# One head's matmuls in the delta rule's step loop, grouped by direction instead of by kind

## What was changed

The change rewrites the order in which PE issues the matmuls of a head's block. Before, they stand by kind: `kd` of both directions, `qd` of both, `eT` of both. After, they stand by direction: `kd`, `qd`, `eT` of direction 0, and then the same three of direction 1. The matmuls, their operands, their places in PSUM and the semaphores are the same, and the signal is still given by the last one.

```diff
-                        def values(d):
+                        for d in range(2):
                             c, t, r = rows_of(n, d)
-                            return t, r, hd.vn[r, d] if n else hd.u[r, t, d], hd.bank[1][r, d * P:(d + 1) * P]
-                        if n < steps - 1:
-                            for d in range(2):
-                                t, r, v, o = values(d)
+                            v = hd.vn[r, d] if n else hd.u[r, t, d]
+                            if n < steps - 1:
                                 T.matmul(hd.at(2 + d, 0), hd.kd[r, t, d], v, start=True, stop=True)
-                        if n:
-                            for d in range(2):
-                                t, r, v, o = values(d)
+                            o = hd.bank[1][r, d * P:(d + 1) * P]
+                            if n:
                                 T.matmul(o, hd.qd[:, t, d, r], hd.s[:, d], start=True, stop=False)
-                        for d in range(2):
-                            t, r, v, o = values(d)
                             last = T.matmul(o, hd.eT[r, t, d, r], v, start=n == 0, stop=True)
                         last.then_inc(dn_so, 1)
```

## The program it belongs to

```python
def step(s, inp):
    qd, kd, uc, wc, qkc, gl = inp
    v_new = uc - jnp.einsum("bhck,bhkv->bhcv", wc, s)
    o = jnp.einsum("bhck,bhkv->bhcv", qd, s) + jnp.einsum("bhij,bhjv->bhiv", qkc, v_new)
    s = s * gl[..., None, None] + jnp.einsum("bhck,bhcv->bhkv", kd, v_new)
    return s, o
```

## Where the time went without the edit

| | us |
|---|---|
| median of 3 runs | 3178.54 |
| lowest and highest run | 3173.62 and 3184.77 |
| the profiled execution's own time | 3178.54 |
| span of its trace | 3176.5 |
| PE busy (share of the span) | 3069.7 (97%) |
| DVE busy | 1995.9 (63%) |
| ACT busy | 1400.2 (44%) |
| POOL busy | 307.2 (10%) |

### Profiler output for the unedited kernel

One profiled execution on the slowest core, in us unless ns is written; L12 is line 12 of the kernel. 1 busy time (PEld: TensorE's weight loads), 2 busy tenths in 40 slices (PEclk: granted clock), 3 DMA queues, 4 the chain that ended last, 5 costly groups with the idle time before them and its releaser, 6 DMA issues.

```text
span 3176.5 us, 43264 instructions
## 1 busy us (share of the span) xinstructions
PE 3069.7 (97%) x14671; PEld 2529.3 (80%) x14671; DVE 1995.9 (63%) x2655; ACT 1400.2 (44%) x1756; POOL 307.2 (10%) x301
## 2 busy tenths in 40 slices
PE   8999999999999999999999898899999999999997
PEld 7877678887888888878788776678878788888886
DVE  6756766656677766776586656545455566566665
ACT  5444444454444444445444421244445444444443
POOL 0005940000000000000000443400000000000000
PEclk9999999999999999999999987799999999999999
DMA  6554333456555655544554300145555555655553
GB/s 219 178 183 152 129 126 124 134 191 206 185 179 187 198 190 185 185 165 167 191 173 164 106 1 0 33 138 192 192 175 184 178 191 179 198 190 186 190 186 132
DMA packets 142087, 513.19 MB, mean 162 GB/s; under 512 B 16128, under 2 KB 16896, under 8 KB 141504
## 3 DMA queue, kind: packets, MB, share of 16 engines
q1 hardware_dynamic: 140416, 504.25, 48.3%
q0 software_dynamic: 1168, 7.32, 0.6%
q10 hardware_dynamic: 432, 0.66, 0.1%
HBM read 510.06 MB, written 2.10 MB: 161 GB/s over the span
## 4 chain that ended last, share of the span: by engine, by line
PE 70%; issue 24%; POOL 3%; DVE 2%; DMA 1%; ACT 1%; DVEq 0%; POOLq 0%; SPq 0%; ACTq 0%
PE bank L1868 19%; PE bank L1870 19%; PE bank L1869 19%; PE bank L2257 1%; PE bank L2263 1%; PE bank L1965 1%; PE bank L2269 1%; PE bank L1892 1%; PE bank L2306 1%; PE bank L2315 1%; PE bank L2303 0%; PE bank L2118 0%; PE bank L2092 0%; POOL xs L546 0%; PE bank L2161 0%
## 5 line engine op out<-in xcount | busy, mean ns | idle before, releaser
L1170 DVE TENSOR_TENSOR w_lo<-w_raw,w_hi 128x1024 fp32r<-128x1024 f32 x952 | 1178.6, 1249 | 871.2 <-ACT w_hi L699 870.8
L699 ACT CAST w_hi<-w_raw 128x1024 fp32r<-128x1024 f32 x952 | 999.2, 1052 | 1355.6 <-PE bank L1870 1311.6
L1868 PE MATMUL bank<-w_hi,a_hi 128*128 128x512 f32 x2816 | 1116.8, 397 | 10.5 <-DVE w_lo L1170 6.1
L1870 PE MATMUL bank<-w_hi,a_lo 128*128 128x512 f32 x2816 | 1099.8, 391 | 0.0
L1869 PE MATMUL bank<-w_lo,a_hi 128*128 128x512 f32 x2816 | 1099.2, 390 | 0.0
L1868 PEld LDWEIGHTS bank<-w_hi,a_hi 128*128 128x128 f32 x2816 | 530.8, 188 | 125.7 <-issue 12.5
L1870 PEld LDWEIGHTS bank<-w_hi,a_lo 128*128 128x128 f32 x2816 | 530.3, 188 | 112.5
L1869 PEld LDWEIGHTS bank<-w_lo,a_hi 128*128 128x128 f32 x2816 | 530.9, 189 | 110.8 <-issue 3.9
L509 POOL TENSOR_TENSOR rstd<-rstd,neg_half 128x2 f32<-128x2 f32 x7 | 5.5, 783 | 2165.0 <-DVE rstd L1199 2165.0
L1868 PE MATMUL bank<-w_hi,m_hi 128*128 128x512 f32 x512 | 200.3, 391 | 5.1 <-DVE m_lo L1815 5.1
L1869 PE MATMUL bank<-w_lo,m_hi 128*128 128x512 f32 x512 | 200.0, 391 | 0.0
(11 more groups left out here) (430 smaller groups left out, 2649.7 us busy)
## 6 DMA issues: line engine op xcount, KB each, us to landing
w_raw<-weights SPq DMA_DIRECT2D x952, 512.0 KB, 4.2
gain<-gains POOLq DMA_DIRECT2D x3, 1024.0 KB, 5.6
h<-x_tok SPq DMA_DIRECT2D x4, 512.0 KB, 10.3
w_proj_sb<-w_proj POOLq DMA_DIRECT2D x1, 2048.0 KB, 10.4
out<-xn_m SPq DMA_DIRECT2D x4, 512.0 KB, 3.5
level_sb<-c_level POOLq DMA_DIRECT2D x1, 768.0 KB, 5.3
dft_t_sb<-c_dft_t ACTq DMA_DIRECT2D x1, 512.0 KB, 3.7
w_raw<-w_dt SPq DMA_DIRECT2D x1, 256.0 KB, 11.2
```

Of the source, the lines that this page charges most:

```text
L699: nc.scalar.copy(w_hi[:, s, :], w_raw[:, s, :]).then_inc(hi_ready, 1)
L1170: V.tensor_tensor(w_lo[:, s, :], w_raw[:, s, :], w_hi[:, s, :].bitcast(F32), ALU.subtract).then_inc(lo_ready, 1)
L1868: T.matmul(psum[t][:], left_hi[:, ts], wh, start=first, stop=False)
L1870: last = T.matmul(psum[t][:], left_lo[:, ts], wh, start=False, stop=final)
```

## Timing with the edit

| | before | after |
|---|---|---|
| median (lowest to highest), us | 3178.94 (3173.62 to 3184.77), 4 runs | 3227.70 (3226.74 to 3228.21), 4 runs |
| span of the profiled execution | 3176.5 | 3226.4 |
| PE busy | 3069.7 | 3122.7 |
| DVE busy | 1995.9 | 1994.7 |

A forecast was written before the change was run, and what follows sets the result against it. PE, busy for 97% of the span, was taken as the bound. Steps of 1.65, 7.88 and 2.48 gave 12.0 us a turn, 48.0 for 4 turns; 3178.5 + 48 = 3226.5, stated as 3226, range 3215 to 3242.

The forecast's parts named there:

- The pairs stream at once, and the change parts them: PE blocks: both directions' matmuls run together, 0.62 us a group; parted, a group of one costs as much as two.
- Each change of form is paid in full: PE weight loads: each wait 0.22 or 0.33 us at a change of form, so all six groups are paid, 48 us.
- The sum: Step loop: the added costs of all steps come to 12.0 us a turn, 48.0 us for 4 turns.
- n = 0: First step of the loop, clock 1.00: `kd` 0.42 and `eT` 0.43 more per head, 1.70, less slack: 1.65 us.
- DVE's slack: First step: DVE is late by some 0.05 to 0.08 us, which absorbs that much of the added PE time.
- The other three steps: Clock 0.50: 1.97 us more per block at n = 1 and 2, 7.88 together; 2.48 at n = 3.
- All of it on the path, nothing else moved: Step loops: added PE time is hidden by nothing; over 3 us a turn outside the loops would mean a miss.
- the 2 us more that I had named as a sign: Changed kernel's timeline: DVE's wait for a block should be about 2 us longer.
- The clock: Step loop: taken as 1.00 at n = 0 and 0.50 at n = 1 to 3, as before the change.
- Rival 2: Step loop: clock stays at 1.00 as PE has fewer idle gaps; loop 22.6 us, total 3192 us; chance 0.09.
- Rivals 3 and 4: 3: a lone matmul costs half a pair, 3172 us, chance 0.03; 4: PE still pairs across the order, 3179 us, 0.04.
- Rival 5: The two `eT` already run in series, both writing bank 1, so splitting them is free; 3208 us; chance 0.02.

The follow-up runs named there:

- e1: Changed kernel's order with `kd` of both directions together again, `qd` and `eT` still by direction; ratio 1.0099 to the kernel before.
- e2: Changed kernel's order by direction, but direction 1 runs backwards (kd0 qd0 eT0 eT1 qd1 kd1); ratio 1.0093 to the kernel before.
- e4: Kernel before, with each `kd` matmul issued twice in a row (kd0 kd0 kd1 kd1); ratio 0.9983 to the kernel before.
- e5: Kernel before, with `kd` issued twice in alternation (kd0 kd1 kd0 kd1); ratio 0.9972 to the kernel before.
- e11: Changed kernel, with redundant full-array matmuls added in PE's waits for DVE; ratio 1.0118 to the kernel before.
- e7: Kernel before, reordered by kind over both heads (both heads' `qd`, then `kd`, then `eT`); ratio 0.9987 to the kernel before.
- e10: Order by kind over both heads, with redundant full-array matmuls in PE's waits for DVE; ratio 0.9977 to the kernel before.
- e9: Kernel before, with redundant full-array matmuls added in PE's waits for DVE; 3159.4 us against 3173.0, ratio 0.9958.

## Review

### Why the prediction was right, point by point

- **The pairs stream at once, and the change parts them.** Held: a group of one takes 0.62 or 0.72 where a group of two did. e1 gives a part of the pairs back and their share of the time, e2 forms pairs over the heads, e4 and e5 put two more matmuls into the time of one.
- **Each change of form is paid in full.** Held: in the changed kernel's loop every load behind a change of form waits, 0.22 or 0.33 at clock 0.50. The Trainium skill's rule (TensorEngine Tiling (Array Packing), Key Properties), that changing the mode drains the array, agrees with these rows, including 1855.19, where the halves are disjoint. The Trainium skill's rule on loads that overlap where the rows differ (TensorE: Matmul & The Clock Gate, The mechanism) didn't carry over a change of form.
- **The sum.** 11.5 a turn was measured where I had 12.0. The step that missed is n = 0. I put it at 1.65; it is 1.3 (first `kd` to the next step's: 4.84 instead of 3.55). Two terms were off. Head a's `eT` took 0.43 in the earlier trace rows, and I took that as its length; but the 0.24 idle in the row below it waits for DVE. Without such a wait `eT` takes 0.36 (1848.94 to 1849.30), and both blocks grew by 1.45 (1848.53 to 1851.62, before 1844.00 to 1845.64), not 1.70. And DVE's slack, from the `wT x s` of head a to the next `kd`, gave 0.16 (1.91 before, 1.75 after), not 0.05 to 0.08. The other three steps came out as worked out: 3.9 and 3.9 for n = 1 and 2 (3.94 each), 2.4 for n = 3 (2.48).
- **All of it on the path, nothing else moved.** Held for the loops; DVE, ACT and POOL do the same work, and DVE's longest wait for head a's block went from 1.6 to 3.6 us, the 2 us more that I had named as a sign. But four loops explain 46 of the 49.9 us between the spans. The 4.5 us ahead of the loops come with no change of code. The clock differs there in places (1775.1 to 1778.4 at 0.50 after and 1.00 before), but how much of the 4.5 that makes is open; over the twelve profiled kernels here the first loop begins anywhere from 1844.0 to 1849.8. That the median came within 2 us of 3226 is partly luck: the loops gave 2 us less than the 48, and the start of the first gave 4.5 more.
- **The clock.** Forecast as unchanged, and it was: 1.00 in n = 0, 0.50 after. Rival 2 fell with that. Its price was too high: I worked out 22.6 us for a loop at 1.00, and e11's first turn, with fillers, took 20.7, since a group of `qd` or `eT` takes 0.36 there and not 0.42.
- Rivals 3 and 4 fell with the first point; a matmul that isn't held up by an earlier one, as rival 4 wants it, is seen in e4 only, within one form. Rival 5, `eT` already in series because of the shared bank, falls by the changed kernel: `eT` alone takes 0.61 or 0.62, as long as the two together, though both write bank 1. Splitting them was not free.

### What to carry to other kernels

In these runs small matmuls in different halves of the array overlapped as long as all that stood between them in the queue had one form (rows times columns of weights), and no longer once another form stood between. So keep the partners of a pair together, and count the changes of form beside the matmuls. To go further and order by form over both heads gave nothing clear here: e7's time is not clear of no change, and at full clock the loop was longer (e10, 14.2 against 13.5 in e9). To see whether a pair overlaps, compare the group's length, start to start, with its passes in series at the same clock; a busy sum alone doesn't tell. Where a stretch of small matmuls runs at clock 0.50 with waits in it, a few redundant full-size matmuls in these waits can be worth more than a better order: here 13.6 us for three matmuls in each of the steps n = 1 to 3.

### What the runs showed of the hardware that I had not expected

- More matmuls made the kernel no slower: with `kd` issued twice the loop went from 17.6 to 14.7 us, as the granted clock stayed at 1.00.
- The same repeats in groups of one left the clock at 0.50 with PE busy 95% of the time (28.03 of 29.50 us).
- Within a form, the matmul of one half doesn't wait for the one of the other half ahead of it: kd0 kd0 kd1 kd1 and kd0 kd1 kd0 kd1 both take 0.65 us at clock 1.00.
- The scatter of the kernel before goes with its clock: 3160.0 us at a mean of 0.988, 3184.3 at 0.976.
- Pairs also form between different heads, banks and source lines, starts 0.01 us apart; this was e2's theory.
